# A two-layer diffusion backbone on eight cores: weight ring reordered, first projection by halves of the features

### Which function is being tuned?

```python
mod = silu(cond) @ w_mod[l] + b_mod[l]         # 6 vectors: shift1, scale1, gate1, shift2, scale2, gate2
h = x * (1 + scale1) + shift1
q, k, v, xb, xc = split(h @ w_in)              # attention, RG-LRU and conformer inputs
merge = sum_b sigmoid(h @ w_merge)_b * (branch_b @ w_branch_b)   # three branches
x = LN(ALPHA * x + gate1 * (merge @ w_out))
h2 = x * (1 + scale2) + shift2
g, u = split(dwconv3(h2 @ ffn_w_up))
x = LN(ALPHA * x + gate2 * ((gelu(g) * u) @ ffn_w_down))
```

### Which lines change?

The first layer's seven chunks come as two tiles of 896 columns, one for each half of the features (4 of 8 row blocks), and the modulation tiles are ordered 0, 2, (first half tile), 1, 3, (second half tile). Shift and scale are made in two halves. Seven first-half-token groups do matmuls 0 to 3 into seven banks, stay open over modulation tiles 1 and 3, and then do 4 to 7. In both layers tile `up 0` moves ahead of modulation tiles 10 and 11. The LRU weights, the next layer's query weights and the next layer's cached keys and values are issued at other places of GpSimd's program.

```diff
-WIN_TILES = ([(0, 256), (256, 256), (512, 384), (1280, 512), (1792, 512)],
+WIN_TILES = ([(0, 896), (0, 896), (1280, 512), (1792, 512)],
              [(0, 512), (512, 384), (1280, 512), (1792, 512)])
-GLU_TILE = (3, 2)
+GLU_TILE = (2, 2)
...
         if l == 0:
-            names += [(("mod", 0, j), 8, 512) for j in range(4)]
-        names += [(("win", l, j), 8, WIN_TILES[l][j][1]) for j in range(GLU_TILE[l])]
+            names += [(("mod", 0, j), 8, 512) for j in (0, 2, 1)] + [(("win", 0, 0), 4, 896)]
+            names += [(("mod", 0, 3), 8, 512), (("win", 0, 1), 4, 896)]
+        else:
+            names += [(("win", l, j), 8, WIN_TILES[l][j][1]) for j in range(GLU_TILE[l])]
...
         names += [(("out", l, j), 8, 512) for j in range(2)]
+        names += [(("up", l, 0), 8, 512)]
         names += [(("mod", l, j), 8, 512) for j in range(ATT_MOD, 12)]
-        names += [(("up", l, j), 8, 512) for j in range(11)]
+        names += [(("up", l, j), 8, 512) for j in range(1, 11)]
...
-    H_ACT = 3
+    H_ACT = (0, 1, 4, 5)
...
     def pe_attn_in(pe, l):
-        for cname, th in BY_HALF:
-            pe_win(pe, l, cname, (th,), banks.turn8)
+        if l == 0:
+            for cname, th in BY_HALF[:7]:
+                pe_win(pe, l, cname, th, range(4))
+            pe_mod(pe, 0, 1)
+            pe_mod(pe, 0, 3)
+            for cname, th in BY_HALF[:7]:
+                pe_win(pe, l, cname, th, range(4, 8))
+            for cname, th in BY_HALF[7:]:
+                pe_win(pe, l, cname, th)
+        else:
+            for cname, th in BY_HALF:
+                pe_win(pe, l, cname, th)
...
-        for j in range(4):
-            pe_mod(pe, 0, j)
+        pe_mod(pe, 0, 0)
+        pe_mod(pe, 0, 2)
...
-        dve_mod_a(dve, 0)
-        dve_first_h(dve, 0)
+        dve_mod_first(dve, 0)
+        dve_first_h(dve, 0, (2, 3))
+        dve_mod_first(dve, 1)
+        dve_first_h(dve, 0, (6, 7))
...
         pool.tile = 0
+        pool_weights(pool, 2)
+        pool_x(pool, 0, (0, 1))
         pool_weights(pool, 3)
-        pool_x(pool, 0)
         pool_layer_start(pool, 0)
-        pool_use(pool, ("mod", 0, 1))
+        pool_weights(pool, 4)
+        pool_x(pool, 0, (2, 3))
+        pool_weights(pool, 5)
         pool_rope(pool, 0)
-        pool_use(pool, ("win", 0, 0), 2)
-        pool_x(pool, 1)
+        pool_x(pool, 1, range(4))
         pool_rope(pool, 1)
...
-            pool.dma_start(lruw[:], lruw_d[l]).then_inc(ld["lruw"], l)
-            if l > 0:
+                pool.dma_start(lruw[:], lruw_d[l]).then_inc(ld["lruw"], l)
                 pool.wait_ge(h_ok, (l, 0, 7, 1))
...
             for j in range(4, ATT_MOD):
                 pool_use(pool, ("mod", l, j))
+                if l == 0 and j == 5:
+                    pool.dma_start(lruw[:], lruw_d[l]).then_inc(ld["lruw"], l)
...
                 if c % 2 == 0:
                     pool_use(pool, ("up", l, c // 2))
+                if c == 16 and l + 1 < DEPTH:
+                    pool_queries(pool, l + 1)
...
             if l + 1 < DEPTH:
-                pool_context(pool, l + 1)
-                pool_queries(pool, l + 1)
                 for j in range(4):
                     pool_use(pool, ("mod", l + 1, j))
             pool_use(pool, ("dn", l, 4))
+            if l + 1 < DEPTH:
+                pool_context(pool, l + 1)
             pool_proj_ln(pool, l, "2", "dn", (("dn", l, 5), ("dn", l, 6), ("dn", l, 7)))
```

More of the change, by code:

```diff
@@ L560, in pe_mod @@
         if n4s[0] == 0 and j == 0:
+            pe_bank(pe, ("mod", l, "A0" if l == 0 else "A"), MODB)
+        elif l == 0 and j == 1:
             pe_bank(pe, ("mod", l, "A"), MODB)
@@ L572, in pe_mod, with win_weight @@
             w_end[wpos[("mod", l, j)]] = ("mod", l, j)
-    def pe_win(pe, l, cname, ths=(0, 1), turn=banks.turn):
+    def win_weight(pe, l, cname, kc):
         col = WIN_CHUNKS.index(cname) * 128
[L576 to L591, removed]
@@ L593, in pe_attn_in, with pe_win @@
-    def pe_attn_in(pe, l):
-        for cname, th in BY_HALF:
-            pe_win(pe, l, cname, (th,), banks.turn8)
+        if l == 0:
+            return pe_weights(pe, ("win", 0, kc // 4))[:, kc % 4, col:col + 128]
+        j = 0 if col < 512 else 1
+        return pe_weights(pe, ("win", l, j))[:, kc, col - 512 * j:col - 512 * j + 128]
+    def pe_win(pe, l, cname, th, kcs=range(8)):
+        group = ("win", l, cname, th)
+        if kcs[0] == 0:
+            pe_bank(pe, group, banks.turn8())
+        ps = PG(group)
+        for kc in kcs:
+            w = win_weight(pe, l, cname, kc)
+            pe.wait_ge(h_dve if l == 0 and kc not in H_ACT else h_ok, (l, 0, kc, th))
+            if cname != "v":
+                ins = pe.matmul(ps, w, hT[:, kc, tsl(th)], start=(kc == 0), stop=(kc == 7))
+                continue
+            for q in range(4):
+                blk = th * 4 + q
+                ins = pe.matmul_shared(ps[:, q * 128:(q + 1) * 128], hT[:, kc, blk * 128:(blk + 1) * 128], w,
+                                       start=(kc == 0 and q == 0))
+        if kcs[-1] == 7:
+            ins.then_inc(grp, group)
+            for j in range(2):
+                w_end[wpos[("win", l, j)]] = group
@@ L597, in pe_scores @@
+    def pe_attn_in(pe, l):
+        if l == 0:
+            for cname, th in BY_HALF[:7]:
[9 more added lines that the diff above has]
+                pe_win(pe, l, cname, th)
     def pe_scores(pe, l, gi):
@@ L1019, in act_first_h @@
     def act_first_h(act, th):
-        act.wait_ge(mod_ok, (0, "A"))
-        for c in range(H_ACT):
+        for c in H_ACT:
+            act.wait_ge(mod_ok, (0, "A0" if c < 4 else "A"))
             act.wait_ge(xin_in[4 * th + c // 2], 0)
@@ L1306, in dve_rope, with dve_mod_first, dve_first_h @@
         dve.wait_ge(rot_ok, (l, name, th))
-    def dve_first_h(dve, th):
-        dve.wait_ge(mod_ok, (0, "A"))
-        for c in range(H_ACT, 8):
+    def dve_mod_first(dve, half):
+        quads = lambda ap: ap.rearrange("p (a b) -> p a b", b=4)[:, half:4:2, :]
+        event = ("mod", 0, "A" if half else "A0")
+        dve.wait_ge(grp, ("mod", 0, 3 if half else 2))
+        dve.tensor_tensor(quads(modT[:, 0, 0:16]), quads(PB(MODB)[:, 0:16]), quads(V(0, "bmod", 0, 16)), ALU.add).then_inc(by_dve, event)
+        dve.wait_ge(by_dve, event)
+        dve.tensor_scalar(der[:, 4 * half:4 * half + 4], modT[:, 0, 8 + 4 * half:12 + 4 * half], 1.0,
+                          ALU.add).then_inc(mod_ok, (0, event[2]))
+    def dve_first_h(dve, th, chunks):
+        dve.wait_ge(mod_ok, (0, "A" if chunks[-1] > 3 else "A0"))
+        for c in chunks:
             dve.wait_ge(xin_in[4 * th + c // 2], 0)
@@ L1317, in dve_attn @@
             if l == 0 and (name, th) == X1_AT:
-                dve_first_h(dve, 1)
+                dve_first_h(dve, 1, (2, 3, 6, 7))
             dve.wait_ge(ld["rope%d" % th], 0)
@@ L1639, in pool_proj_ln, with pool_x @@
         pool_pair(pool, l, tag, kind, 1, 3)
-    def pool_x(pool, th):
-        for p in range(4):
+    def pool_x(pool, th, pairs):
+        for p in pairs:
             pool.dma_start(xT[:, 2 * p:2 * p + 2, tsl(th)],
@@ L1853, in _weight_tile @@
         m = w_in_ext[l][:, c0:c0 + nc_]
+        if kind == "win" and l == 0 and j < 2:
+            m = m[j * 512:(j + 1) * 512]
     elif kind == "dn":
```

### Where does the old version spend its time?

How to read it: one execution, slowest core, us unless ns; L and a number is a source line. 1 busy time by engine, 2 the same in 40 slices (tenths; PEclk the granted TensorE clock), 3 DMA queues, 4 the chain that set the end, 5 groups by cost and what they waited for, 6 DMA issues and landing times.

```text
span 1225.7 us, 19888 instructions; the slowest of 8 cores (1210.1 to 1225.7 us)
## 1 busy us (share of the span) xinstructions
PE 1114.7 (91%) x7106; PEld 527.4 (43%) x7106; DVE 731.8 (60%) x1170; ACT 640.2 (52%) x722; POOL 251.1 (20%) x266
## 2 busy tenths in 40 slices
PE   0489989999997999997999998999999799999994
PEld 0246534444443444443444653444444344444441
DVE  0345465668558888761357646566755787787154
ACT  1148787854246664541236878775324655545133
POOL 4310011000022333351124001100003133333110
PEclk9999999999998999998999999999999888999998
DMA  9999426345947456549064981533593735552112
GB/s 139 220 170 158 88 60 116 67 89 91 198 91 115 81 108 112 93 73 163 2 112 80 204 179 45 116 78 78 106 200 73 130 70 93 96 109 48 24 44 94
DMA packets 56672, 129.08 MB, mean 105 GB/s; under 512 B 7488, under 2 KB 35712, under 8 KB 52608
## 3 DMA queue, kind: packets, MB, share of 16 engines
q0 software_dynamic: 40896, 98.97, 49.1%
q1 hardware_dynamic: 15680, 28.84, 7.7%
HBM read 202.69 MB, written 10.52 MB: 174 GB/s over the span
## 4 chain that ended last, share of the span: by engine, by line
PE 76%; DMA 9%; DVE 6%; issue 4%; ACT 3%; POOL 1%; SPq 1%; POOLq 0%; ACTq 0%; DVEq 0%
PE ps L153 70%; PE ps L156 6%; DMA sb_wsl<-w_mod 5%; DMA sb_wsl<-wts 4%; ACT sb_arena L162 2%; DVE sb_arena L165 2%; DVE sb_xT L165 1%; DVE sb_arena L171 1%; SPq L189 1%; ACT L162 1%; POOL sb_arena L165 1%; DVE sb_xT L171 0%; DMA sb_upad<-sb_confT 0%; PE ps L159 0%; DVE sb_arena L180 0%
## 5 line engine op out<-in xcount | busy, mean ns | idle before, releaser
L153 PE MATMUL ps<-sb_hT,sb_wsl 128*128 128x512 bf16 x2624 | 603.3, 388 | 26.9 <-DMA sb_wsl<-wts 17.8
L153 PEld LDWEIGHTS ps<-sb_hT,sb_wsl 128*128 128x128 bf16 x2624 | 259.5, 99 | 354.5 <-issue 82.9
L171 DVE SCALAR_TENSOR_TENSOR sb_arena<-ps,sb_vecs,sb_arena 128x1020 f32<-128x1020 f32 x176 | 220.6, 1273 | 58.9 <-ACT sb_arena L162 58.8
L162 ACT ACTIVATE sb_arena<-ps,sb_vecs 128x1024 f32<-128x1024 f32 x104 | 123.6, 1189 | 160.2 <-PE ps L153 78.8
L162 ACT ACTIVATE sb_arena<-ps 128x1024 bf16<-128x1024 f32 (+3 forms) x152 | 132.3, 911 | 62.5 <-PE ps L153 37.9
L171 DVE SCALAR_TENSOR_TENSOR sb_xT<-ps,sb_der,sb_xT 128x512 f32<-128x512 f32 x64 | 47.7, 749 | 139.2 <-PE ps L153 139.0
L162 ACT ACTIVATE sb_arena<-ps,sb_hbm 128x512 f32<-128x512 f32 x96 | 65.4, 687 | 111.3 <-PE ps L153 80.1
L162 ACT ACTIVATE sb_arena<-sb_xT 128x512 bf16<-128x512 f32 x64 | 40.3, 630 | 148.2 <-DVE sb_xT L171 131.9
L189 POOL DMA_DIRECT2D sb_wsl<-wts x67 | 37.4, 558 | 356.6 <-PE ps L153 311.7
L165 DVE TENSOR_TENSOR sb_xT<-sb_xT,sb_arena 128x512 f32<-128x512 f32 x160 | 106.4, 719 | 3.7 <-DVE sb_arena L171 0.5
L162 ACT ACTIVATE sb_arena<-sb_arena 128x1024 bf16<-128x1024 f32 (+2 forms) x88 | 84.4, 972 | 12.3 <-DVE sb_arena L168 6.3
(11 more groups left out here) (120 smaller groups left out, 1190.3 us busy)
## 6 DMA issues: line engine op xcount, KB each, us to landing
sb_wsl<-wts POOLq DMA_DIRECT2D x31, 1024.0 KB, 10.1
sb_wsl<-w_mod POOLq DMA_DIRECT2D x24, 1024.0 KB, 15.9
sb_wsl<-wts POOLq DMA_DIRECT2D x26, 768.0 KB, 9.6
sb_upad<-sb_confT SPq DMA_DIRECT2D x128, 71.3 KB, 2.5
sb_arena<-wts POOLq DMA_DIRECT2D x8, 704.0 KB, 13.0
sb_wsl<-wts POOLq DMA_DIRECT2D x8, 704.0 KB, 11.0
sb_xT<-x POOLq DMA_DIRECT2D x8, 512.0 KB, 34.4
sb_xT<-x SPq DMA_DIRECT2D x8, 512.0 KB, 13.1
```

The lines of the kernel that those rows point to most:

```text
L153: return Ins(self.e and self.e.matmul(out, lhsT, rhs, start=start, stop=stop))
L162: return Ins(self.e and self.e.activation(out=out, in_=in_, func=func, **kw))
L171: return Ins(self.e and self.e.scalar_tensor_tensor(out=out, in0=in0, scalar=scalar, in1=in1, op0=op0, op1=op1))
```

### What were the times without the change?

| what | value |
|---|---|
| time, median of 3 runs (lowest to highest) | 1232.33 us (1230.99 to 1289.72) |
| the profiled execution: its time | 1227.27 us |
| its span on the slowest core | 1225.7 us (cores 1210.1 to 1225.7) |
| TensorE matmuls busy | 1114.7 us (91%) |
| VectorE, ScalarE, GpSimd busy | 60%, 52%, 20% |
| TensorE waiting for modulation tiles | 40.4 us in 5 waits + 2.3 us in one, 35.3 + 2.3 of it before 130 us |
| TensorE waiting for other ring tiles | 17.8 us in 4 waits, 10.8 of it before 130 us |
| chain that ended last | PE 76%, DMA 9%, DVE 6% |

### What happened to the run time?

New time over old: 1.0158, so slower.

The changed kernel takes 1250.8 us (median of 4 runs, 1249.8 to 1251.6), the kernel before beside it 1231.66 us. The ratio is 1.0158, 95% interval 1.0138 to 1.0178: 19 us slower.

A forecast was written before the change was run, and what follows sets the result against it. Where the change acts, TensorE was taken to be on the path, waiting mostly for weight tiles from one GpSimd queue and four ring slots. 2 x (5 + 8.5) - 2.3 - 2.5 = +22 us gave 1254 us, between 1236 and 1266.

The forecast's parts named there:

- two stalls a layer from the reordered weight ring: Both layers, weight ring with up 0 moved ahead: waits for tile 11 and up 2 lose 2 x (5 + 8.5) us.
- moved transfers: Modulation tile awaited at 88.47 us and last modulation tile at the layer boundary: gains of 2.3 and about 2.5 us.
- the prologue: First projection of layer 0: four-of-eight groups fill idle time before the second half of x and shorten nothing behind it, 0 us.
- The wait for up 2: Up stage, each layer: up 2 issued where up 4 was, lands 9.2 us later; 7 us stall plus 1.5 at lower clock.
- The wait for modulation tile 11: Before the last LayerNorm sum, each layer: sum some 4.6 us later, scaled features behind it too; 5 us lost a layer.
- The transfer ahead of modulation tile 4: Tile awaited at 88.47 us: LRU weights no longer stand in front of it, so its 2.3 us wait goes.
- The layer boundary: Last modulation tile goes first, ending a 5.1 us hold; cache loads now precede GpSimd's pair sums; about 2.5 us gained.

### Why was the prediction right, and where a term was off?

The forecast was 1254 us as a sum: two stalls a layer from the reordered weight ring, 27 us, less about 5 us from moved transfers, and nothing from the prologue. Measured were 1250.8 us against 1231.66. The main cause is the one named: with tile up 0 moved ahead of the two modulation tiles, and nothing else changed, the kernel before went to 1.026 of its time (32 us). With up 0 put back behind them and the rest of the change kept, the kernel took 1213 us where the kernel before took 1222.9, so the rest gains some 10 us, about twice what was forecast.

- **The wait for up 2: right, in mechanism and size.** With two modulation tiles between up 0 and up 1, GpSimd, which issues three tiles ahead, reaches only up 1 at the first channel. Up 2 then leaves after GpSimd's product of channel 1, when TensorE is about to need it. Expected were a 7 us wait and 1.5 us of lower clock a layer; the trace has waits of 8.3 us in both layers, and in layer 0 the granted clock was 0.50 just behind the wait, which cost some 2 us more, an estimate from the pace of the matmuls (11 in 4.85 us, where the kernel before did 70 in 16.46). Issuing up 2 one channel earlier gave back 17 us in the kernel before with the ring reordered, 8.6 a layer.
- **The wait for modulation tile 11: right in size, its path shown in part.** Expected were 5 us a layer, because TensorE does the last LayerNorm sum only after that tile. The stretch from output projection to channel 6 of up lost 13.6 and 12.0 us in the two layers; less 8.6 for up 2, that leaves 5.0 and 3.4. In the kernel before with the ring reordered and up 2 issued earlier, the stretch lost 5.1 and 4.5 us on four cores. That the cost runs through the sum is less sure: with the sums put ahead of the tile, the kernel before with the ring reordered lost 7.5 us less in the two layers together, and the waits for scaled features shrank, but the changed kernel with the same edit showed no gain. The rest of the 32 us was not taken apart.
- **The prologue: right in sum by luck, not in its reason.** The forecast held that the groups of four fill idle time and shorten nothing, and gave them 0 us. Attention did start only 0.5 us later on the mean of six cores. But with groups of eight on the same new tiles it started 4 us later still (by ratio the kernel was at 1.022, on another chip). At that point the half groups earn back what the new tiles and their order cost, because only half of the first token half's matmuls are left when the second half tile lands at 55 us. That a loss of 4.6 us and a gain of 4.1 cancel was no part of the forecast. Whether the 4 us reach the end stays open: the profiled executions with whole and with half groups ended within 0.3 us of each other in the mean.
- **The transfer ahead of modulation tile 4: mis-sized.** The step "its 2.3 us wait goes" took the slowest core's wait for all. On the other cores it was 2.5 to 7.7 us. The wait went on all of them, and from the start of attention to the branch projections the changed kernel gained 6.9 us on the mean of six cores. Part of the gain is clock that the wait had cost: the three of these cores that had waited 5.8 to 7.7 us gained 7.6 to 11.8, and their granted clock over 80 to 250 us was 0.95 to 0.96 before and 0.99 to 1.00 after; the three that had waited 2.3 to 2.5 us gained 3.4 to 3.9, and had 0.98 to 0.99 before. Core 3, with 7.7 us, had 0.53 over 84 to 98 us, close to the lower level of 1.2 GHz, and 1.00 after. The transfer named, the LRU weights, explains the wait only in part: with them alone put back, six cores waited again, but 0.9 to 3.9 us. What else shortened this load stays open.
- **The layer boundary: right.** Expected 2.5 us of gain, because the cache loads would delay the pair sums; from the start of the down projection to the next layer's input projection it was 2.1, where the kernel before with the ring reordered gained 0.3. The 5.1 us wait for the last modulation tile became a 5.07 us wait for GpSimd.

The sum, 27 - 2.3 - 2.5, with the gain of 6.9 in place of 2.3 and the measured 25.6 and 2.1, gives 16.6; with the smaller stretches the starts add to 19.2. So the total came out close because the ring's 27 was well sized and because the gain of the moved transfers, too small in the forecast, was partly offset by losses of some 2.6 us in stretches that it did not name.

### What carries over to other kernels?

A tile moved forward in a ring moves every tile behind it back: count, for each, in which of the issuer's steps the look-ahead reaches it and when its slot's former user ends, and compare that with the engine's need. Here a move that removed a 3 to 4 us wait for one tile made two of about 8 us in each layer. The Trainium skill ("DMA: Bandwidth & Descriptors", "Rules for kernel authors") says to issue a DMA early and wait on it late; the trace agrees, since in the kernel before with the ring reordered up 2 was awaited 8.9 and 8.8 us on the slowest core, and 1.5 and 2.9 when it was issued a channel earlier. And a wait's worth is read on all cores: the slowest core had the smallest of eight waits for modulation tile 4 (2.3 us, up to 7.7 on the others).

### What did the runs show of the hardware?

The granted clock fell on pairs of neighbouring cores. In the whole change run on another chip, core 3 from 80 to 250 us (columns: us, busy time and count of TensorE, weight loads, VectorE, ScalarE, GpSimd, granted clock, DMA share, GB/s):

```profile
80.00:110.00 30.00, 29.41 (x361) 16.95 (x359) 12.13 (x33) 22.62 (x24) 4.95 (x6) 0.81 1.04 144
110.00:140.00 30.00, 29.56 (x402) 18.48 (x400) 15.55 (x47) 23.24 (x25) 1.09 (x2) 0.81 0.81 127
...
200.00:250.00 50.00, 50.00 (x309) 21.54 (x308) 29.25 (x35) 36.14 (x37) 4.34 (x3) 0.92 0.45 93
```

and core 1 of the same execution:

```profile
80.00:110.00 30.00, 27.97 (x378) 16.79 (x376) 12.33 (x34) 23.85 (x26) 4.95 (x6) 1.00 1.06 147
110.00:140.00 30.00, 29.00 (x452) 19.24 (x448) 15.56 (x47) 25.10 (x28) 1.62 (x3) 1.00 0.81 131
```

At 0.81, which is neither of the clock's two levels, core 3 does 402 matmuls where core 1 does 452 in 30 us. A run with such a pair took 1261 us, one without 1244. It showed on three chips in 18 of 23 runs of kernels with the half groups, and in none of 15 runs of the kernels without them (whole groups, or the ring's order in the kernel before); on the first chip it showed in none of the change's four. What sets it off was not tried.

The Trainium skill ("TensorE: Matmul & The Clock Gate", "Seeing it yourself") tells of a peak-current limit that takes a whole die to 13/16 of the clock once three of its cores run dense matmuls. The share agrees with 0.81; here two neighbouring cores had it and another core of their die had 1.00, so the measurement decides as to which cores.
